# A new order of work in the keys' stage, and products of a tile of ones while the first weights load

## The chip, the cores and the metric

One Trainium2 chip, all 8 of its cores. Every core runs the same program on its own 128 of the 1024 tokens; no core sends anything to another. The time is the device time of the slowest core in microseconds (us).

## What is computed

The reference is one layer of a hybrid encoder on x (1024 tokens, 1024 columns): token mixing by gated linear attention and retention in chunks of 64, cross-attention into 256 memory tokens, and a squared-ReLU MLP with 4096 hidden columns, each on an RMS-normalised input and added to the residual, then a last norm. The change lies in what leads to the keys and gates of the mixing:

```
proj = rmsnorm(x, g) @ w_in            # gla q, k, v, low rank, gate; retention q, k, v, gate
log_a = log_sigmoid(g_lr @ w_gate + b_gate) / 16
bcum = cumsum(log_a within the chunk)
contrib = einsum(kc * exp(b_last - bcum), vc)      # added up over all earlier chunks
```

A core needs the state that all earlier tokens leave behind. So each core projects keys and low-rank gates for its own tile of 128 tokens (tile 0) and for the seven tiles before it (tiles 1 to 7; for tokens that don't exist, zeros), and only then goes on with its own tile.

## The kernel before

Every large product is made in three: each fp32 operand is split into a rounded high part (ScalarE, a copy to fp32r) and a remainder (VectorE, a subtraction), and TensorE multiplies high by high, high by low and low by high (L1407, L1408, L1409, the helper `three`). So each operand passes ScalarE and then VectorE before TensorE may have it. Five engine programs are written out by hand, each an ordered list; semaphores tie them, and an instruction that waits holds everything behind it on its engine.

**The keys' weights** come in five transfers (KEY_LOADS), as eight slices of 128 rows (kt 0 to 7), 528 columns each: 256 gla keys, 16 low-rank columns, 256 retention keys. ScalarE makes their high part with the norm's gain as scale, VectorE the low part (L1107).

**The keys' stage on TensorE** (`keys`, `turn_glr`, `gates`, `exponents`, `own_products`): `keys(n, kts)` makes six products per slice for tile n, 272 and 256 columns wide. First slices 0 to 3 of tile 0, slices 0 to 3 of tile 1, slices 4 to 7 of tile 0 (which ends with k_done 1), then tile 1's rest and tiles 2 to 7. Each slice of tile 0 waits for the high and low part of its weights. Within tile n stand, for tile n-1, `turn_glr` (transpose of the low-rank columns, L1443), `gates` (their product with w_gate, L1450), and `exponents` (L1459, L1463; the sum over later tokens of la, the log gate). From n = 4 on, `own_products(n-2)` follows tile n: one unit (1 MB of w_in, 512 rows by 512 columns) against the core's own tile, into bank PROJ_BANK. It needs the own tile multiplied by the gain, in high and low part: `scaled_hi` and `scaled_lo`, eight instructions each.

**On ScalarE** per tile: `xt_hi_of` (high part of a tile), `row_norm` (sum of squares and the norm's factor), `glr_of` (low-rank columns out of PSUM), `gate_ln` (three activations on the gates), `key_decay` (exp of the exponents), `k2_hi_of` (high part of the decayed keys), `split_to` (high part of a unit of weights), `project` (own product out of PSUM). `scaled_hi` (L714) stands here, between key_decay(1) and the split of the first unit, ahead of xt_hi_of(4).

**On VectorE** per tile: `glr_t_of`, `xt_lo_of`, `decayed_keys`, `log_gate` (makes la), `gate_sum`, `split_keys_lo`, `lo_to` (low part of units), and once `scaled_lo` (L1029) in step 3.

**Loads.** One queue, SyncE's: key weights and tiles 0 and 1 first, then h, the constants, tile 2, rows, tables, tile 3, and so on. Three slots hold tiles 1 to 7, so tile 4 is issued when tile 1's keys are done (k_done 2). Tile 0 is loaded a second time into own_x, since its low part had overwritten it (L567, behind tile 4's load).

Of the kernel before, what the change touches and what calls it, by code (L numbers as in the profile page):

```python
# [16 lines left out]
ALU = mybir.AluOpType  # L17
# [7 lines left out]
P = 128  # L25
# [121 lines left out]
KEY_LOADS = ((0, 1), (1, 2), (2, 4), (4, 6), (6, 8))  # L147

KEYS_AHEAD = 4

HALVES = slice(0, D // 2), slice(D // 2, D)

# [16 lines left out]
def build(nc, xt_in, xr_in, x_in, mem_in, w_in, wk_in, wg_in, consts_in, rope_in, gains_in, gfin_in, out):  # L169
    with ExitStack() as ctx:  # L170
# [345 lines left out]
        def _(sp):  # L516
# [44 lines left out]
            for n in range(XT_SLOTS + 1, TILES):  # L561
                if n == XT_SLOTS + 1:
                    load_rows(XT_SLOTS)
                load_xt(n)
                if n == XT_SLOTS + 1:
                    sp.wait_ge(k_done, 1)
                    sp.dma_start(own_x[:, :], xt_in[0, :, :]).then_inc(own_reloaded, 16)  # L567
                    load_unit(U_Q)
                load_rows(n)
                if XT_SLOTS + 1 < n < TILES:  # L570
                    load_unit(U_Q + n - XT_SLOTS - 1)
# [34 lines left out]
        def _(act):  # L606
# [104 lines left out]
                chain.done(A.activation(squared, rstd[:, n:n + 1], ACT.Square))  # L711
                copy(kdr[:, n, 0:HEADS], consts[:, C_KDEC + n * HEADS:C_KDEC + (n + 1) * HEADS], squared).then_inc(rstd_ready, 1)

            def scaled_hi():  # L714

                act.wait_ge(own_reloaded, 16)
                act.wait_ge(k_done, 1)
                for kt in range(KT):
                    c = slice(kt * P, (kt + 1) * P)
                    last = copy(a0_hi[:, c], own_x[:, c], gains[:, G_MIX + kt:G_MIX + kt + 1])  # L720
                last.then_inc(scaled_hi_ready, 1)

            def project(i, dst):

                act.wait_ge(proj_done, 2 * (i + 1))
                copy(dst, ps[:, PROJ_BANK, :], rstd[:, 0:1]).then_inc(proj_ready, 1)

            for n in range(TILES):
                if n == U_Q + 1 + U_LAG + 1:
                    project(0, q_own[:, :])  # L730
                if n >= 1:
                    gate_ln(n - 1)
                if n >= 3:
                    k2_hi_of(n - 2)
                if n == TILES - 2:
                    xf_hi_of(0)
                glr_of(n)
                if n == 0:
                    xt_hi_of(2)

                if n == TILES - 1:
                    project(1, gate[:, 0:512])
                if n >= 2:
                    key_decay(n - 1)
                if n == TILES - 1:
                    xf_hi_of(1)
                if n == 2:
                    scaled_hi()
                split_to(min(n + 1, U_VG))
                if 1 <= n < TILES - 2:  # L750
                    xt_hi_of(n + 2)
                if n + 1 < TILES:
                    row_norm(n + 1)
            k2_hi_of(TILES - 2)
            xf_hi_of(2)
            gate_ln(TILES - 1)
# [232 lines left out]
        def _(dve):  # L989
# [33 lines left out]
            def first_lo_of(i):  # L1023
# [2 lines left out]
                raw, hi, lo = (x[:, HALVES[i]] for x in xt_slot(1))  # L1026
                V.tensor_tensor(lo, raw, hi.bitcast(F32), ALU.subtract).then_inc(xt_lo_ready if i else first_half_lo, 1)

            def scaled_lo():  # L1029

                dve.wait_ge(scaled_hi_ready, 1)
                for kt in range(KT):
                    c = slice(kt * P, (kt + 1) * P)
                    last = V.scalar_tensor_tensor(a0_lo[:, c], own_x[:, c], gains[:, G_MIX + kt:G_MIX + kt + 1],  # L1034
                                                  a0_hi[:, c].bitcast(F32), ALU.mult, ALU.subtract)
                last.then_inc(scaled_lo_ready, 1)
# [73 lines left out]
                    first_lo_of(0)  # L1110
                    first_lo_of(1)
            dve.wait_ge(consts_loaded, 16)
            for n in range(TILES):
                if n >= 1:
                    glr_t_of(n - 1)
                if 1 <= n <= 3:
                    xt_lo_of(n + 1)
                if n == 1:
                    dve.wait_ge(tables_loaded, 32)
                if n >= 4:  # L1120
                    split_keys_lo(dve, V, n - 3)
                if n == 2 or n >= 4:
                    decayed_keys(n - 2)
                if n >= 1:
                    log_gate(n - 1)
                if n >= 3:
                    gate_sum(n - 1)
                if n == 2:
                    decayed_keys(1)
                if 4 <= n < TILES - 1:  # L1130
                    xt_lo_of(n + 1)
                if n == 3:
                    scaled_lo()
                lo_to(n)
            split_xf_lo(dve, V, 0)
            split_keys_lo(dve, V, TILES - 3)
            decayed_keys(TILES - 2)
            glr_t_of(TILES - 1)
# [260 lines left out]
        def _(pe):  # L1399
# [21 lines left out]

            LOWER, UPPER = range(HALF_KT), range(HALF_KT, KT)

            def keys(n, kts):

                _, hi, lo = xt_slot(n)
                for kt in kts:
                    if n == 0:
                        pe.wait_ge(wk_hi_ready, kt + 1)
                        pe.wait_ge(wk_lo_ready, kt + 1)  # L1430
                    t, w_h, w_l = slice(kt * P, (kt + 1) * P), key_part(w_hi, kt), key_part(w_lo, kt)
                    for bank, c in ((n % 3, slice(0, KEY_A)), (3 + n % 3, slice(KEY_A, KEY_COLS))):
                        last = three(ps[:, bank, 0:c.stop - c.start], hi[:, t], lo[:, t], w_h[:, c], w_l[:, c], kt == 0, kt == KT - 1)
# [42 lines left out]
                part(ps[:, PROJ_BANK, :], u, a0_hi, a0_lo, (LOWER, UPPER)[i], i == 0, i == 1).then_inc(proj_done, 1)  # L1476

            pe.wait_ge(fills, 1)
            def tile_ready(n):
                pe.wait_ge(xt_hi_ready, n + 1)  # L1480
                pe.wait_ge(xt_lo_ready, n + 1)
# [481 lines left out]
```

## Time and profile before

Three timed runs: 361.45 us median (360.65 to 362.19). The profile is of one execution of 361.42 us, on its slowest core, core 7.

| | us |
|---|---|
| time of the profiled execution | 361.42 |
| span of core 7 (first to last instruction) | 359.6 |
| spans of the eight cores | 355.8 to 359.6 |
| TensorE busy | 339.1 |
| VectorE, ScalarE busy | 250.3, 232.7 |
| ScalarE, high part of a unit, mean of one | 1.908, a start every 1.80 |
| ScalarE, tile's high part; high part of decayed keys; low-rank copy | 1.05; 0.62, a start every 0.52; 0.26 |
| ScalarE, the three activations of gate_ln | 0.37, 0.42, 0.42, together 1.25 |
| VectorE, low part of a unit, mean of one | 2.284 |
| VectorE, tile's low part; log_gate; gate_sum; glr_t | 1.21; 0.42; 0.42; 0.28 |

Times are from the span's start. An engine's row gives start, length, engine, line, operation, what is written from what, and in brackets the idle time ahead of it with what ended it. The rows of TensorE overlap: a product's modelled end lies behind the next one's start, so its pace is read from starts. One plain fp32 product is two records (x2).

### The profile page before, as it was taken

What the parts mean: (1) busy time and instruction counts of PE and PEld (TensorE: products, weight loads), DVE (VectorE), ACT (ScalarE), POOL (GpSimd) and SP (SyncE); (2) the same over time, 40 slices, a digit from 0 to 9 for tenths busy, and PEclk for the clock granted to TensorE, in tenths of its full rate; (3) what the DMA queues carried; (4) which work ended last, traced back from release to release, by engine and by line L of the source; (5) the groups of instructions that cost most, each with busy time, mean ns of one, the idle gap of its engine ahead of it and who ended that gap; (6) DMA issues with size and microseconds to landing.
All of it is one profiled execution on the core that took longest, in us unless ns stands there. A gap on an engine that the chain in (4) does not pass through costs nothing.

```text
span 359.6 us, 4835 instructions; the slowest of 8 cores (355.8 to 359.6 us)
## 1 busy us (share of the span) xinstructions
PE 339.1 (94%) x1872; PEld 287.5 (80%) x1872; DVE 250.3 (70%) x294; ACT 232.7 (65%) x336; POOL 9.6 (3%) x11
## 2 busy tenths in 40 slices
PE   0699889999999999999999999999999999999993
PEld 0699778898788888987999888888778888888882
DVE  1534287768578972864769858597797997977743
ACT  3557886676457643525668458476689977987722
POOL 0000000000000004500000000000000000000000
PEclk9999999999999999999999999999999999999998
DMA  7996977334930003055489995993999999999601
GB/s 151 311 315 209 312 269 235 117 104 124 323 151 2 1 0 118 12 223 233 179 256 299 310 347 188 285 358 125 299 310 342 347 334 352 337 301 347 243 1 58
DMA packets 13463, 79.36 MB, mean 221 GB/s; under 512 B 1632, under 2 KB 1792, under 8 KB 5376
## 3 DMA queue, kind: packets, MB, share of 16 engines
q1 hardware_dynamic: 13296, 79.03, 66.8%
q8 instruction: 15, 0.25, 0.2%
q14 instruction: 8, 0.07, 0.1%
q10 hardware_dynamic: 144, 0.02, 0.0%
HBM read 78.52 MB, written 0.52 MB: 220 GB/s over the span
## 4 chain that ended last, share of the span: by engine, by line
PE 90%; ACT 3%; DMA 3%; DVE 1%; issue 1%; SPq 0%; DVEq 0%; ACTq 0%
PE ps L1407 28%; PE ps L1409 27%; PE ps L1408 27%; PE ps L1567 3%; DMA w_raw<-wk_in 3%; PE ps L1450 1%; PE ps L1624 1%; PE ps L1628 1%; PE ps L1459 1%; ACT w_hi L612 1%; ACT a_hi L612 1%; DVE own_x_lo L1034 1%; PE ps L1463 1%; PE ps L1602 1%; PE ps L1615 0%
## 5 line engine op out<-in xcount | busy, mean ns | idle before, releaser
L1014 DVE TENSOR_TENSOR w_raw_lo<-w_raw,w_hi 128x2048 fp32r<-128x2048 f32 x61 | 137.4, 2284 | 14.4 <-ACT w_hi L612 14.4
L612 ACT ACTIVATE w_hi<-w_raw 128x2048 fp32r<-128x2048 f32 x62 | 116.5, 1908 | 9.3 <-DMA w_raw<-w_in 9.2
L1407 PE MATMUL ps<-w_hi,a_hi 128*128 128x512 f32 (+1 forms) x232 | 92.5, 399 | 11.4 <-DVE w_raw_lo L1107 11.1
L1408 PE MATMUL ps<-w_raw_lo,a_hi 128*128 128x512 f32 (+1 forms) x232 | 90.5, 390 | 0.0
L1407 PEld LDWEIGHTS ps<-w_hi,a_hi 128*128 128x128 f32 x232 | 44.6, 192 | 21.8 <-issue 10.3
L1409 PE MATMUL ps<-w_hi,own_x_lo 128*128 128x512 f32 (+2 forms) x136 | 52.9, 389 | 0.0
L1408 PEld LDWEIGHTS ps<-w_raw_lo,a_hi 128*128 128x128 f32 x232 | 44.8, 193 | 8.3
L1409 PE MATMUL ps<-w_hi,a_lo 128*128 128x512 f32 x96 | 37.7, 393 | 0.0
L1407 PE MATMUL ps<-w_hi,xt_hi 128*128 128x272 f32 x112 | 34.6, 309 | 1.6 <-issue 1.6
L1408 PE MATMUL ps<-w_raw_lo,xt_hi 128*128 128x272 f32 x112 | 32.3, 288 | 0.0
L1409 PE MATMUL ps<-w_hi,xt_raw_lo 128*128 128x272 f32 x112 | 32.2, 288 | 0.0
L1409 PEld LDWEIGHTS ps<-w_hi,own_x_lo 128*128 128x128 f32 x136 | 26.7, 196 | 5.4
L1407 PEld LDWEIGHTS ps<-w_hi,xt_hi 128*128 128x128 f32 x112 | 21.7, 194 | 4.2 <-issue 4.1
L1407 PE MATMUL ps<-k_hi,xf_hi 128*128 128x512 f32 x56 | 22.5, 402 | 0.0
L1409 PE MATMUL ps<-k_hi,xr_raw_lo 128*128 128x512 f32 x56 | 21.9, 390 | 0.0
L1408 PE MATMUL ps<-k_lo,xf_hi 128*128 128x512 f32 x56 | 21.9, 390 | 0.0
L1408 PEld LDWEIGHTS ps<-w_raw_lo,xt_hi 128*128 128x128 f32 x112 | 21.7, 194 | 0.1
L1409 PEld LDWEIGHTS ps<-w_hi,xt_raw_lo 128*128 128x128 f32 x112 | 21.6, 193 | 0.0
L1409 PEld LDWEIGHTS ps<-w_hi,a_lo 128*128 128x128 f32 x96 | 18.0, 188 | 4.2
L612 ACT ACTIVATE a_hi<-ps 128x512 fp32r<-128x512 f32 x14 | 8.3, 594 | 19.8 <-PE ps L1567 19.8
L1407 PE MATMUL ps<-mem_hi,w_hi 128*128 128x256 f32 x64 | 18.5, 288 | 0.0
L1409 PE MATMUL ps<-mem_hi,w_raw_lo 128*128 128x256 f32 x64 | 18.0, 281 | 0.0
(210 smaller groups left out, 534.8 us busy)
## 6 DMA issues: line engine op xcount, KB each, us to landing
w_raw<-w_in SPq DMA_DIRECT2D x62, 1024.0 KB, 11.8
xt_raw<-xt_in SPq DMA_DIRECT2D x7, 512.0 KB, 7.2
xr_raw<-xr_in SPq DMA_DIRECT2D x7, 512.0 KB, 10.6
w_raw<-wk_in SPq DMA_DIRECT2D x3, 528.0 KB, 12.2
mem_raw<-mem_in SPq DMA_DIRECT2D x1, 1024.0 KB, 5.1
w_raw<-wk_in SPq DMA_DIRECT2D x2, 264.0 KB, 6.7
own_x<-xt_in SPq DMA_DIRECT2D x2, 256.0 KB, 5.4
h<-x_in SPq DMA_DIRECT2D x1, 512.0 KB, 11.5
```

The costliest lines, as they stand in the source:

```text
L612: return A.activation(dst, src, ACT.Copy, scale=scale)
L1014: V.tensor_tensor(lo_of(u), raw_of(u), hi_of(u).bitcast(F32), ALU.subtract).then_inc(w_lo_ready, 1)
L1034: last = V.scalar_tensor_tensor(a0_lo[:, c], own_x[:, c], gains[:, G_MIX + kt:G_MIX + kt + 1], a0_hi[:, c].bitcast(F32), ALU.mult, ALU.sub ...
L1407: T.matmul(dst, a_hi, b_hi, start=start, stop=False)
L1408: T.matmul(dst, a_hi, b_lo, start=False, stop=False)
L1409: return T.matmul(dst, a_lo, b_hi, start=False, stop=stop)
L1450: T.matmul(ps[:, GATE_BANK, 0:GK_COLS], glr_t[0:GATE_ROWS, n % 2, :], wg[0:GATE_ROWS, :], start=True, stop=True).then_inc(z_done, 1)
L1459: last = T.matmul(dst, mixer_table(C_SUF, P), la_of(n), start=True, stop=n == 1)
L1463: last = T.matmul(dst, ones[:, :], la_sum[:, (n - 1) % 2, :], start=False, stop=True)
L1567: last = T.transpose(ps[:, bank, (col + b) * P:(col + b + 1) * P], src[:, b * P:(b + 1) * P], ident)
L1602: last = T.matmul(ps[:, bank, b * 2 * DV:(b + 1) * 2 * DV], src[0:CHUNK, b * P:(b + 1) * P], v_own[0:CHUNK, c:c + 2 * DV], start=True, sto ...
L1624: T.matmul(ps[:, bank, c], at[:, g * HEADS + hd, :], v_own[:, g * 512 + hd * DV:g * 512 + (hd + 1) * DV], start=True, stop=False, skip_gro ...
```

## The change

Four things are done. On SyncE the second load of own_x is issued ahead of tile 4's load and waits for tile 0's end alone. `scaled_hi` moves from ScalarE to VectorE, behind xt_lo_of(4). ScalarE's and VectorE's lists of the keys' stage are written in another order: on ScalarE xt_hi_of(n+2), row_norm(n+1) and gate_ln(n) come ahead of the split of the unit, k2_hi_of and glr_of behind it; on VectorE the tile's low part comes ahead of log_gate, and the first split_xf_lo ahead of the last lo_to. And TensorE multiplies `ones` by `ones` (128x128, plain fp32, into PROJ_BANK, never read): 18 times at the start, and 7, 4 and 1 times ahead of the waits for key slices 1, 2 and 3.

```diff
+ONES_BEFORE = {1: 7, 2: 4, 3: 1}
 # SyncE
                 if n == XT_SLOTS + 1:
                     load_rows(XT_SLOTS)
+                    sp.wait_ge(k_done, 1)
+                    sp.dma_start(own_x[:, :], xt_in[0, :, :]).then_inc(own_reloaded, 16)
                 load_xt(n)
                 if n == XT_SLOTS + 1:
-                    sp.wait_ge(k_done, 1)
-                    sp.dma_start(own_x[:, :], xt_in[0, :, :]).then_inc(own_reloaded, 16)
                     load_unit(U_Q)
 # ScalarE
-            for n in range(TILES):
-                if n == U_Q + 1 + U_LAG + 1:
-                    project(0, q_own[:, :])
-                if n >= 1:
-                    gate_ln(n - 1)
-                if n >= 3:
-                    k2_hi_of(n - 2)
-                if n == TILES - 2:
-                    xf_hi_of(0)
+            for n in range(2):
+                if n:
+                    gate_ln(0)
                 glr_of(n)
                 if n == 0:
                     xt_hi_of(2)
-
+                if n == 1:
+                    xt_hi_of(3)
+                row_norm(n + 1)
+            gate_ln(1)
+            glr_of(2)
+            xt_hi_of(4)
+            key_decay(1)
+            row_norm(3)
+            gate_ln(2)
+            split_to(3)
+            for n in range(3, TILES):
+                k2_hi_of(n - 2)
+                glr_of(n)
+                if n == U_Q + U_LAG + 1:
+                    project(0, q_own[:, :])
                 if n == TILES - 1:
                     project(1, gate[:, 0:512])
-                if n >= 2:
-                    key_decay(n - 1)
+                key_decay(n - 1)
+                if n == TILES - 2:
+                    xf_hi_of(0)
+                if n < TILES - 2:
+                    xt_hi_of(n + 2)
+                if n < TILES - 1:
+                    row_norm(n + 1)
                 if n == TILES - 1:
                     xf_hi_of(1)
-                if n == 2:
-                    scaled_hi()
+                if n < TILES - 1:
+                    gate_ln(n)
                 split_to(min(n + 1, U_VG))
-                if 1 <= n < TILES - 2:
-                    xt_hi_of(n + 2)
-                if n + 1 < TILES:
-                    row_norm(n + 1)
 # VectorE
+            def scaled_hi():
+                dve.wait_ge(own_reloaded, 16)
+                dve.wait_ge(k_done, 1)
+                for kt in range(KT):
+                    c = slice(kt * P, (kt + 1) * P)
+                    last = V.tensor_scalar(a0_hi[:, c], own_x[:, c], gains[:, G_MIX + kt:G_MIX + kt + 1], None, ALU.mult)
+                last.then_inc(scaled_hi_ready, 1)
...
+            glr_t_of(2)
+            xt_lo_of(4)
+            scaled_hi()
+            log_gate(2)
+            gate_sum(2)
+            scaled_lo()
+            lo_to(3)
+            for n in range(4, TILES):
+                glr_t_of(n - 1)
+                split_keys_lo(dve, V, n - 3)
+                decayed_keys(n - 2)
+                if n < TILES - 1:
                     xt_lo_of(n + 1)
-                if n == 3:
-                    scaled_lo()
+                log_gate(n - 1)
+                gate_sum(n - 1)
+                if n == TILES - 1:
+                    split_xf_lo(dve, V, 0)
                 lo_to(n)
-            split_xf_lo(dve, V, 0)
 # TensorE
+            def products_of_ones(count):
+                for _ in range(count):
+                    T.matmul(ps[:, PROJ_BANK, 0:P], ones[:, :], ones[:, :], start=True, stop=True)
...
                     if n == 0:
+                        products_of_ones(ONES_BEFORE.get(kt, 0))
                         pe.wait_ge(wk_hi_ready, kt + 1)
                         pe.wait_ge(wk_lo_ready, kt + 1)
...
             pe.wait_ge(fills, 1)
+            products_of_ones(18)
```

## Rows read from the trace of the kernel before

**Rows 1.** Spans and granted TensorE clock of the cores.
```profile
core 0: 355.8 us, clock 0.995
...
core 7: 359.6 us, clock 0.997
```

**Rows 2.** Page of core 7: busy us (share of the span) xinstructions.
```profile
PE 339.1 (94%) x1872; PEld 287.5 (80%) x1872; DVE 250.3 (70%) x294; ACT 232.7 (65%) x336; POOL 9.6 (3%) x11
```

**Rows 3.** Stage of core 7: length, busy PE, PEld, DVE, ACT, POOL; clock, DMA share, GB/s.
```profile
60.00:340.00 280.00, 279.66 (x1514) 234.58 (x1514) 211.22 (x230) 187.31 (x249) 9.10 (x5) 1.00 0.67 226
```

**Rows 4.** TensorE of core 7 in order of time, 36 to 54 us.
```profile
36.18 0.60 PE L1459 MATMUL ps<-la_sum,tables 128*128 128x256 f32 x2
...
41.79 0.28 PE L1409 MATMUL ps<-w_hi,xt_raw_lo 128*128 128x256 f32 x1
43.64 0.36 PE L1407 MATMUL ps<-w_hi,xt_hi 128*128 128x272 f32 x1 [1.56 <-issue]
...
46.13 0.70 PE L1459 MATMUL ps<-la,tables 128*128 128x256 f32 x2 [0.80 <-DVE la L1049]
...
51.08 0.69 PE L1450 MATMUL ps<-wg,glr_t 32*128 32x256 f32 x2 [0.82 <-DVE glr_t L1065]
...
53.27 0.39 PE L1407 MATMUL ps<-w_hi,a_hi 128*128 128x512 f32 x1
```

**Rows 5.** TensorE of core 7 in order of time, 8 to 24 us.
```profile
8.39 0.56 PE L1407 MATMUL ps<-w_hi,a_hi 128*128 128x272 f32 x1 [8.39 <-DVE w_raw_lo L1107]
...
12.04 0.57 PE L1407 MATMUL ps<-w_hi,a_hi 128*128 128x272 f32 x1 [2.00 <-DVE w_raw_lo L1107]
...
14.43 0.57 PE L1407 MATMUL ps<-w_hi,a_hi 128*128 128x272 f32 x1 [0.72 <-DVE w_raw_lo L1107]
...
17.21 0.43 PE L1407 MATMUL ps<-w_hi,xt_hi 128*128 128x272 f32 x1
...
19.63 0.29 PE L1409 MATMUL ps<-w_hi,xt_raw_lo 128*128 128x256 f32 x1
...
21.22 0.29 PE L1407 MATMUL ps<-w_hi,a_hi 128*128 128x272 f32 x1
...
24.13 0.28 PE L1407 MATMUL ps<-w_hi,xt_hi 128*128 128x272 f32 x1
```

**Rows 6.** ScalarE of core 7 in order of time, 29 to 43 us.
```profile
29.88 1.06 ACT L612 ACTIVATE xt_hi<-xt_raw 128x1024 fp32r<-128x1024 f32 x1 [0.84 <-DMA xt_raw<-xt_in]
...
33.27 0.38 ACT L655 ACTIVATE ln_t<-ps 128x256 f32<-128x256 f32 x1 [0.16 <-PE ps L1450]
...
37.09 2.44 ACT L612 ACTIVATE a_hi<-own_x,gains 128x128 fp32r<-128x128 f32 x8
...
41.24 1.04 ACT L612 ACTIVATE xt_hi<-xt_raw 128x1024 fp32r<-128x1024 f32 x1
```

**Rows 7.** VectorE of core 7 in order of time, 34 to 51 us.
```profile
34.58 0.42 DVE L1049 SCALAR_TENSOR_TENSOR la_sum<-ps,ln_t 128x256 f32<-128x256 f32 x1 [1.20 <-ACT ln_t L657]
...
46.45 2.19 DVE L1034 SCALAR_TENSOR_TENSOR own_x_lo<-own_x,gains,a_hi 128x128 fp32r<-128x128 f32 x8
48.56 2.28 DVE L1014 TENSOR_TENSOR w_raw_lo<-w_raw,w_hi 128x2048 fp32r<-128x2048 f32 x1
```

**Rows 8.** Tile 4's load (issued at 28.15 us): from issue to landing.
```profile
DMA to landing us min/median/max: 5.5/5.5/5.5
```

**Rows 9.** VectorE of core 7, the diagonal for the memory's norm.
```profile
175.94 0.48 DVE L1237 TENSOR_SCALAR diag<-consts,stat 128x128 f32<-128x128 f32 x2
```

**Rows 10.** TensorE of core 7, two plain fp32 products with ones (four records).
```profile
178.75 0.60 PE L1679 MATMUL ps<-diag,ones 128*128 128x128 f32 x4
```

**Rows 11.** VectorE of core 7 in order of time, 15 to 20 us.
```profile
15.34 1.29 DVE L1027 TENSOR_TENSOR xt_raw_lo<-xt_raw,xt_hi 128x512 fp32r<-128x512 f32 x2 [0.37 <-ACT xt_hi L612]
17.00 2.81 DVE L1107 SCALAR_TENSOR_TENSOR w_raw_lo<-w_raw,gains,w_hi 128x528 fp32r<-128x528 f32 x4 [0.38 <-ACT w_hi L612]
```

**Rows 12.** One us of core 3, columns as in rows 3.
```profile
43.00:44.00 1.00, 1.00 (x7) 1.00 (x5) 0.06 (x1) 0.94 (x4) 0.00 (x0) 0.50 1.03 303
```

More of the change, by code:

```diff
@@ L712, in row_norm @@
                 copy(kdr[:, n, 0:HEADS], consts[:, C_KDEC + n * HEADS:C_KDEC + (n + 1) * HEADS], squared).then_inc(rstd_ready, 1)
[L714 to L721, printed above, removed]
             def project(i, dst):
@@ L1112, in _ @@
             dve.wait_ge(consts_loaded, 16)
-            for n in range(TILES):
+            for n in range(3):
                 if n >= 1:
                     glr_t_of(n - 1)
-                if 1 <= n <= 3:
                     xt_lo_of(n + 1)
@@ L1119, in _ @@
                     dve.wait_ge(tables_loaded, 32)
[L1120 to L1123, printed above, removed]
+                if n == 2:
+                    decayed_keys(0)
                 if n >= 1:
                     log_gate(n - 1)
-                if n >= 3:
-                    gate_sum(n - 1)
                 if n == 2:
                     decayed_keys(1)
-                if 4 <= n < TILES - 1:
+            glr_t_of(2)
[10 more added lines that the diff above has]
+                if n < TILES - 1:
                     xt_lo_of(n + 1)
-                if n == 3:
-                    scaled_lo()
+                log_gate(n - 1)
+                gate_sum(n - 1)
+                if n == TILES - 1:
+                    split_xf_lo(dve, V, 0)
                 lo_to(n)
-            split_xf_lo(dve, V, 0)
             split_keys_lo(dve, V, TILES - 3)
```

## The prediction

> **What bounds the kernel now.** I read the spans of the eight cores first, then busy time by stage, then TensorE in order of time, and last the ScalarE, VectorE and queue rows beside each of its pauses. The slowest core, core 7, spans 359.6 us [rows 1]; the execution's own time is 361.42 us, so 1.82 us lie around the span. The three timed runs have their median at 361.45, the same within 0.03. TensorE is busy for 339.1 us [rows 2], and between 60 and 340 us for 279.66 of 280 [rows 3]. What is won before 60 us therefore moves everything behind it, and nothing else can absorb it: the stream of weights later on is released by TensorE's own progress. All that matters is when TensorE arrives at 53.27 us, where the first own product (L1407, 512 columns) starts [rows 4].
>
> Before that the reader sees two losses. First, TensorE starts a key product at 8.39, pauses 2.00 us before 12.04 and 0.72 before 14.43, and then runs at half pace: 12 starts take 2.78 us from 14.43 to 17.21, 0.23 each, which for 256 to 272 columns is the 1.2 GHz level, and from 19.63 on 13 products take 1.59 us to 21.22, 0.122 each, the 2.4 GHz level [rows 5]. The spacing is what tells the level here. Second, TensorE is idle 1.56, 0.80 and 0.82 us before 43.64, 46.13 and 51.08 [rows 4].
>
> **The change, part by part.** *The new order.* Before 43.64 it is tile 4's low part that is late; its high part is only made at 41.24 [rows 6], behind eight scaled copies (37.09, 2.44 us) and a unit's split. Before 46.13 it is la, before 51.08 the turned low-rank tile [rows 4], which stands on VectorE behind the scaled low parts (46.45, 2.19 us) and a unit's low part (48.56, 2.28 us) [rows 7]. The idle is counted from modelled ends: 41.79 is the last start, the next would have come at 41.91, and came at 43.64, so 1.73 us and not 1.56 are lost, and 0.16 more each at the other two [rows 4]. The three cost 1.56 + 0.80 + 0.82 + 3 x 0.16 = 3.66 us.
>
> The new ScalarE list puts xt_hi(4) right behind glr_of(2), so it starts near 34.6, right behind la(1)'s Ln and one small copy, instead of 41.24, the eight copies go to VectorE, and gate_ln(n) goes ahead of the unit's split. What can be late next? (a) The transfer of tile 4: issued at 28.15 (behind tile 1's last product), landed 5.5 us later, at 33.65 [rows 8]. Now own_x is issued ahead of it, on tile 0's end instead of tile 1's. That puts 512 KB ahead of it, but both are released earlier, so I take 34 to 35 for tile 4; ScalarE asks for it at 34.6. The reload itself had landed by 37.09 without a wait even when issued behind tile 4, and is now first read near 38.4; the unit and the row load behind it keep their order. (b) VectorE's new scaled_hi: no such fp32r copy from a reloaded tile stands in the trace; nearest are two 128x128 tensor_scalar of 0.48 us together [rows 9], 0.20 from start to start, 8 of them 1.7 us; the upper bound is the scaled_lo rate, 2.19 us for eight, the lower none below 8 x 0.14 = 1.1 (half the 0.28 of one). I take 1.7, by the like operation. They fall where VectorE has nothing else until ScalarE's Ln of tile 2, some 1.4 us behind gates(2). (c) With TensorE 1.3 us ahead (below), gates(2) end at 39.0 and VectorE has log_gate(2) at 40.4 and then 0.45 + 0.35 + 2.19 + 2.28 + 0.28 of work to the turned tile 3, done at 45.9. TensorE wanted it at 50.1 (51.08 less the 0.98 of pause), now 1.3 and the two earlier pauses (1.73, 0.96) sooner, at 46.1. That leaves 0.2 in hand, too little to count on. Price: 0.1 us, between 0 and 0.8. (d) gate_ln(n) waits for the gates' product with the split queued behind it, and k2_hi and glr_of behind that: by the table of the profile section 1.25 + 1.80 + 0.52 + 0.26 = 3.8 us from the gates to glr. In tile 4 glr is there at 39.1 + 3.8 = 42.9, wanted two slices (1.46) ahead of 46.1, at 44.6; in tiles 5 to 7 the own products (2.8 us) and exponents (0.9) give more room. Nothing. project(0) one step earlier and project(1) where it was wait for products that key_decay waits for too; split_xf_lo(0) ahead of the last unit comes 2 us earlier and the unit 2 us later, with as much in hand: nothing. The new order gives 3.66 - 0.1 = 3.5 us.
>
> *The products of ones.* They are plain fp32, each two records. Four such records of 128x128 take 0.60 us with a last one of 0.27 [rows 10], so 0.11 per start and 0.22 us per product at the high clock; at the low one twice that, 0.43. The first 18 need only the fill of ones (about 1 us): all slow they would end at 8.8, half of them fast at 7; the first weights are there at 8.39, and the next only at 12.04, so a delay of 0.4 costs nothing. Before slice 1, the 7 take 1.5 us fast, 3.0 slow, where the pause is 2.9 behind a fast slice; before slice 2, 4 take 0.9 or 1.7 in a pause of 1.7; before slice 3, one takes 0.2 to 0.4. On core 7 the rise came at about 19.6, behind 7.6 us of work with one pause of 0.72 [rows 5]; as much from 1 us on gives 8.6, so I take it as high from slice 0's end on and still at 14.43.
>
> What does that save? Slices 2 and 3 then end at 14.43 + 2 x 0.73 = 15.9, plus one product of ones, 16.1. The half low part of tile 1 is there at about 16.0 (15.34 + half of 1.29) [rows 11]. Four slices to 19.0; tile 0's upper four, whose last low part is there at 19.81, to 21.95, where it was 24.13 [rows 5]: 2.2 us. But it is not all kept. Tile 3's transfer lands when ScalarE starts on it at 29.88 after a wait on the DMA, and ScalarE's list from there to gate_ln(1) is unchanged; it waited only 0.16 us for TensorE at 33.27 [rows 6]. So la(1), done at 34.58 + 0.42 = 35.00 [rows 7], can come only 0.16 earlier, at 34.85, and exponents(1), which ran at 36.18 [rows 4], cannot run before 34.9. Of 2.2 us, 1.3 remain, between 0 (clock not held) and 2.2 (tile 3 lands earlier). Tile 3's load was issued long before and doesn't move.
>
> Sum: 3.5 + 1.3 = 4.8 us, so the first own product starts at 53.27 - 4.8, about 48.4; 361.42 - 4.8 = 356.6 us.
>
> The Trainium skill has a rule against early dense work on all cores. Its page "TensorE: Matmul & The Clock Gate" (section "Seeing it yourself", its note on the peak-current limiter) says that a die goes to 13/16 of the clock some microseconds after a third core starts dense products. By it the time would be that of rival (4). The trace disagrees: all eight cores run the same dense program, and the granted clock over the span is 0.995 on core 0 and 0.997 on core 7 [rows 1].
>
> **Rivals.** (1) *The clock is not held, or its gain is hidden.* On core 3 the clock was at 0.50 from 43 to 44 us [rows 12] after a pause in TensorE. The fast products of ones leave about 1.4 us of pause before 12.04 on core 7, and more on a core whose slice 1 is later. If it falls there, slices 2 and 3 run slow again and the keys' start is where it was. Against: in the trace of core 7 a pause of 1.73 us left it high. Only the order counts: 361.42 - 3.5 = 357.9 us. (2) *A stall comes back.* Tile 4 lands at 37 instead of 34 to 35, or scaled_hi takes 2.2, and the turned tile is late by 1 to 2 us. For: own_x is ahead of tile 4 now. Against: both start earlier. 361.42 - 4.8 + 1.8 = 358.4. That the order moves the stall without shortening it at all would leave the products' 1.3: 360.1. (3) *Slower: a unit of weights lands late and holds glr.* ScalarE's split_to waits for the unit's transfer with k2_hi and glr_of queued behind it, and TensorE's turn_glr waits for glr. In tile 4 glr has 1.7 us in hand (42.9 against 44.6), and in tiles 5 to 7 about 3, so it decides from where ScalarE gets the unit 1.7 to 3 us later than it asks for it. If each of four units is 5 us late, tile 4 loses 3.3 and three others 2 each: 361.42 - 4.8 + 9.3 = 365.9. For: the queue behind ScalarE is new. Against: none of TensorE's pauses on core 7 is put down to these units [rows 4], and each is issued earlier now. (4) The clock of the die falls under the dense load, which starts 7 us sooner: 339.1 x 3/16 x 16/13 = 78 us more, 440; nothing in the clock rows speaks for it.
>
> **How the numbers follow.** My forecast 0.63, (1) 0.18, (2) 0.10 at 358.4 and 0.04 near 360.1, (3) 0.04, (4) 0.01. The predicted time is 356.6. Own range: 355.5 (all of the 2.2 us kept) to 357.4. The range for 8 in 10 goes from 355.3 to 358.6, which takes in rival (1) and the first half of (2). A measurement of this kernel tells about 0.5%, 1.8 us, from no change: the forecast, (1) and the first half of (2), plus a little of the rest, lie beyond it: faster 0.90. Within 0.5%: 0.06. Slower: 0.04.
>
> **What would show it.** Right: TensorE has products from about 1 us; key slices 2 and on start 0.12 us apart from 14.4 us; tile 0 ends near 22; exponents(1) starts near 34.9 directly behind la; no pause over 0.3 us between 36 and 53; the first own product starts near 48.4 instead of 53.27. Wrong: starts 0.22 apart after 14.43 (clock); exponents(1) at 34 (tile 3 wasn't the limit) or at 36; a pause before turn_glr or gates(3) (list); w_hi waiting on w_in in ScalarE's rows (rival 3). If the first own product comes 4.8 us earlier and the end does not, my reading that nothing behind 60 us absorbs it is wrong.

## The result, and where the time went

The changed kernel takes 356.55 us (median of 4 runs, 356.26 to 356.70), the kernel before 361.36 (median of 4, 360.65 to 362.19): a ratio of 0.9865 [0.9843, 0.9887]. Forecast were 356.6 us. The two halves of the change carried shares that the forecast had not given them, as the runs below show. Six executions with cores of one die at granted clocks down to 0.81 took 382 to 405 us and enter no figure below; they are among the 60 of kernels with products of ones, the 65 of kernels without had none, and no run says whether that is chance.

Spans and granted TensorE clock of the cores, changed kernel, answering [rows 1]:

```profile
core 0: 352.3 us, clock 0.994
...
core 4: 354.8 us, clock 0.990
...
core 7: 353.9 us, clock 0.995
```

The slowest core is now core 4. Core 7, on which the prediction was worked out, went from 359.6 to 353.9, 5.7 us; core 4 from 358.7 to 354.8, 3.9 us; core 0 from 355.8 to 352.3, 3.5 us. The page of core 4, busy time and the chain that ended last [rows 2]:

```profile
PE 345.4 (97%) x1932; PEld 294.6 (83%) x1932; DVE 252.4 (71%) x302; ACT 230.9 (65%) x328; POOL 9.6 (3%) x11
...
PE 95%; DMA 2%; ACT 1%; DVE 0%; SPq 0%; issue 0%; DVEq 0%; ACTq 0%
```

Two stages of core 4, columns as in [rows 3]:

```profile
0.00:20.00 20.00, 16.90 (x107) 16.74 (x108) 8.47 (x12) 9.56 (x13) 0.50 (x6) 0.91 0.88 241
60.00:340.00 280.00, 279.65 (x1503) 234.28 (x1502) 212.86 (x225) 186.96 (x241) 9.11 (x5) 1.00 0.68 224
```

The long stage is what it was (279.66 busy on core 7 before, 279.65 on core 4 now), so everything was won ahead of 60 us. But in the first 20 us the granted clock of this core is 0.91; on core 7 it is 1.00. That 1.00 is to be read with care. Core 7 of the kernel before has it too, in the same stage, although its starts from 14.43 on were 0.23 us apart [rows 5]:

```profile
0.00:20.00 20.00, 8.89 (x38) 8.39 (x39) 8.47 (x12) 9.64 (x13) 0.50 (x6) 1.00 0.87 241
```

So in these traces the granted clock shows where the pace fell after a rise, and not the half pace before the first rise; that is read from the starts.

TensorE of core 7, changed kernel, in order of time, answering [rows 5] and [rows 4] (L1425 is the former L1407, L1445 the ones, L1468 turn_glr, L1475 the gates, L1484 the exponents):

```profile
0.99 6.45 PE L1445 MATMUL ps<-ones 128*128 128x128 f32 x36 [0.99 <-POOL ones L592]
7.20 0.37 PE L1425 MATMUL ps<-w_hi,a_hi 128*128 128x272 f32 x1
...
8.01 1.73 PE L1445 MATMUL ps<-ones 128*128 128x128 f32 x14
11.30 0.36 PE L1425 MATMUL ps<-w_hi,a_hi 128*128 128x272 f32 x1 [1.56 <-DVE w_raw_lo L1118]
...
13.41 0.36 PE L1425 MATMUL ps<-w_hi,a_hi 128*128 128x272 f32 x1 [0.25 <-DVE w_raw_lo L1118]
...
16.15 0.37 PE L1425 MATMUL ps<-w_hi,xt_hi 128*128 128x272 f32 x1 [0.83 <-DVE xt_raw_lo L1029]
...
34.10 0.60 PE L1484 MATMUL ps<-la_sum,tables 128*128 128x256 f32 x2
...
43.61 0.27 PE L1468 MATMUL ps<-consts,glr 128*32 128x128 f32 x1
...
45.25 0.69 PE L1475 MATMUL ps<-wg,glr_t 32*128 32x256 f32 x2
...
47.44 0.39 PE L1425 MATMUL ps<-w_hi,a_hi 128*128 128x512 f32 x1
```

No key row shown has the 0.57 us of the slow starts [rows 5] any more; exponents(1) come at 34.10 instead of 36.18, and none of the later rows carries idle time. From exponents(1) to the first own product are 13.34 us, before 17.09 [rows 4]. That difference, 3.7 us, is the same on every core: 13.34 to 13.41 now, 17.07 to 17.10 before (17.64 on core 3, where the clock fell, [rows 12]).

The same engine on core 4:

```profile
0.99 6.91 PE L1445 MATMUL ps<-ones 128*128 128x128 f32 x36 [0.99 <-POOL ones L592]
7.65 0.37 PE L1425 MATMUL ps<-w_hi,a_hi 128*128 128x272 f32 x1
...
8.47 1.73 PE L1445 MATMUL ps<-ones 128*128 128x128 f32 x14
12.29 0.36 PE L1425 MATMUL ps<-w_hi,a_hi 128*128 128x272 f32 x1 [2.10 <-DVE w_raw_lo L1118]
...
12.75 0.28 PE L1425 MATMUL ps<-w_hi,a_hi 128*128 128x256 f32 x1
12.87 0.28 PE L1426 MATMUL ps<-w_raw_lo,a_hi 128*128 128x256 f32 x1
...
13.10 1.68 PE L1445 MATMUL ps<-ones 128*128 128x128 f32 x8
14.43 0.57 PE L1425 MATMUL ps<-w_hi,a_hi 128*128 128x272 f32 x1
14.80 0.43 PE L1426 MATMUL ps<-w_raw_lo,a_hi 128*128 128x272 f32 x1
15.03 0.43 PE L1427 MATMUL ps<-w_hi,own_x_lo 128*128 128x272 f32 x1
...
16.17 0.57 PE L1425 MATMUL ps<-w_hi,a_hi 128*128 128x272 f32 x1
...
16.77 0.29 PE L1427 MATMUL ps<-w_hi,own_x_lo 128*128 128x272 f32 x1
...
35.11 0.60 PE L1484 MATMUL ps<-la_sum,tables 128*128 128x256 f32 x2
...
48.45 0.39 PE L1425 MATMUL ps<-w_hi,a_hi 128*128 128x512 f32 x1
```

The clock is high in slice 0 (0.37 us long). Slice 1 lands late on this core, TensorE is idle for 2.10 us before it, and one slice later the four products of ones take 1.68 us instead of 1.05 and the starts are 0.23 apart: 1.2 GHz until about 16.7. Exponents(1) stand at 35.11, which is where core 4 had them before the change too, so its gain arose behind them: from there to the first own product it is 3.75 us shorter, which is the order's part.

### The profile page after: what moved, and what is told of

Its sections match the earlier page's. It is cut to its first block, busy times and chain, and to the rows that moved or that the text cites. A ratio compares the mean times of both kernels' runs of the same rounds, so it can differ in the third digit from the quotient of the medians.

```text
span 354.8 us, 4955 instructions; the slowest of 8 cores (352.2 to 354.8 us)
## 1 busy us (share of the span) xinstructions
PE 345.4 (97%) x1932; PEld 294.6 (83%) x1932; DVE 252.4 (71%) x302; ACT 230.9 (65%) x328; POOL 9.6 (3%) x11
## 4 chain that ended last, share of the span: by engine, by line
PE 95%; DMA 2%; ACT 1%; DVE 0%; SPq 0%; issue 0%; DVEq 0%; ACTq 0%
PE ps L1425 29%; PE ps L1427 28%; PE ps L1426 28%; PE ps L1594 3%; DMA w_raw<-wk_in 2%; PE ps L1475 1%; PE ps L1651 1%; PE ps L1484 1%; PE ps L1655 1%; PE ps L1488 1%; PE ps L1629 1%; PE ps L1445 1%; PE ps L1642 0%; PE ps L1468 0%; SPq L548 0%
## 5 line engine op out<-in xcount | busy, mean ns | idle before, releaser
L1425 PE MATMUL ps<-w_hi,a_hi 128*128 128x512 f32 (+1 forms) x232 | 91.8, 396 | 2.4 <-DVE w_raw_lo L1118 2.1
L1425 PEld LDWEIGHTS ps<-w_hi,a_hi 128*128 128x128 f32 x232 | 44.0, 190 | 12.5 <-ACT w_hi L614 2.3
L1427 PE MATMUL ps<-w_hi,own_x_lo 128*128 128x512 f32 (+2 forms) x136 | 52.0, 383 | 0.0
L1425 PE MATMUL ps<-w_hi,xt_hi 128*128 128x272 f32 x112 | 34.0, 303 | 0.0
L1427 PEld LDWEIGHTS ps<-w_hi,own_x_lo 128*128 128x128 f32 x136 | 25.9, 191 | 5.3
L1425 PEld LDWEIGHTS ps<-w_hi,xt_hi 128*128 128x128 f32 x112 | 21.1, 189 | 2.5 <-issue 2.3
L1425 PE MATMUL ps<-k_hi,xf_hi 128*128 128x512 f32 x56 | 22.5, 402 | 0.0
L1425 PE MATMUL ps<-mem_hi,w_hi 128*128 128x256 f32 x64 | 18.5, 288 | 0.0
```

What stands on the lines that cost most here:

```text
L1425: T.matmul(dst, a_hi, b_hi, start=start, stop=False)
L1427: return T.matmul(dst, a_lo, b_hi, start=False, stop=stop)
```

## Experiments

The ratios are of the runs to those of the kernel before on the same chip. "Core mean" is the mean span over all cores and runs of a kernel, "longest" the mean over the runs of the slowest core's span; a core is called low where its granted clock over the span is 0.993 or less. That counts falls of the clock, not a late first rise.

### The two halves apart

The order alone, run twice:

```diff
-ONES_BEFORE = {1: 7, 2: 4, 3: 1}
+ONES_BEFORE = {}
             pe.wait_ge(fills, 1)
-            products_of_ones(18)
```

> The changed kernel without any product of ones: the new order alone. Theory A (the forecast's sum): the order is worth 3.5 to 3.9 us (three pauses of TensorE, 3.66 us), so 357.6 to 357.9 where the kernel before takes 361.4; no pause over 0.3 us between 36 and 60 us, and the first slices at half pace until 15 to 19.5 us. Theory B (the gain is mostly the clock's): the order is worth under 2 us, 359.5 or more.

Measured: 0.989 [0.9873, 0.9906], core mean 353.88, longest 354.98, no core low. No pause of TensorE between 24 and 60 us on any core.

> The order alone again, beside the changed kernel. By both theories 3.7 to 4.0 us under the kernel before (pauses of TensorE at the keys' stage), ratio 0.989.

Measured: 0.9895 [0.988, 0.991], core mean 353.73, longest 355.05, no core low.

The ones alone, in the kernel before:

```diff
+                        products_of_ones(ONES_BEFORE.get(kt, 0))
                         pe.wait_ge(wk_hi_ready, kt + 1)
...
             pe.wait_ge(fills, 1)
+            products_of_ones(18)
```

> The kernel before with the products of ones (18, 7, 4, 1) and nothing else. Theory A: the clock's gain of 0 to 2.2 us by core, on the slowest core about 1 us: 359.9 to 360.6, and the three pauses of TensorE between 40 and 52 us stand as before. Theory B: 358.0 or less. Theory C (the two need each other, since in the old order ScalarE's list is what TensorE meets anyway): no difference to before, within 0.4 us.

Measured: 0.9996 [0.998, 1.0012], core mean 356.90, longest 358.68. The three pauses stand on seven cores of its profile; on core 7 the first is 2.13 us and the clock falls behind it. 15 of 88 cores were low, and those spanned 358.20 against 356.63 of the others; the longest core was a low one in 7 of 11 runs. The kernel before had 357.72 and 358.93 in the same comparison: the mean core wins 0.8 us, the slowest 0.25, and the time nothing that can be measured.

The changed kernel again, next to the second run of the order:

> The changed kernel itself, to stand beside the order alone on the same chip in the same rounds. Theory A (as forecast): the products of ones are worth about 1 us on the slowest core, so this is 0.8 to 1.3 us under the order alone. Theory B (after the first four runs: the clock falls in the pause on just the core whose weights come late, and that core is the slowest): 0 to 0.5 us under the order alone.

Measured: 0.9884 [0.9859, 0.9908], core mean 353.09, longest 354.75. 6 of 48 cores were low, at 354.98 against 352.82. What the ones add to the order is 353.73 - 353.09 = 0.6 us on the mean core and 355.05 - 354.75 = 0.3 on the slowest; by ratio 0.4 us with overlapping intervals, which can't be told from nothing: the slowest core's span went from 353.2 to 355.8 over the six runs of the changed kernel. The order is worth 3.8 to 4.0 us by its two ratios.

### Was tile 3's transfer the limit?

The prediction held back 0.9 us of the ones for it. Tile 3's load is issued ahead of the tables:

```diff
             load_rows(1)
+            load_xt(3)
             sp.dma_start(tables[:, :], ...)
             sp.dma_start(rope_t[:, :, :, :], rope_in).then_inc(tables_loaded, 16)
-            for n in range(3, XT_SLOTS + 1):
-                load_rows(n - 1)
-                load_xt(n)
+            load_rows(2)
```

> The changed kernel with tile 3's load issued ahead of the tables and of rows 2, two transfers (0.7 MB) and one (0.5 MB) sooner. Theory A (the forecast: tile 3's landing holds exponents(1) back): TensorE comes to exponents(1) up to 0.9 us earlier on the late cores and the time falls by 0.3 to 0.9 us, to about 355.9. Theory B (TensorE itself is what exponents(1) waits for; ScalarE's wait on the transfer is hidden): no difference to the changed kernel, within 0.3 us.

Measured: 0.9882 [0.9859, 0.9906], core mean 353.15, longest 354.75, against 353.09 and 354.75 in the repeat of the changed kernel on another chip. The early load did what it was for: tile 3 landed at 22.9 to 25.0 us on the eight cores, where it was 27.3 to 29.2 in the changed kernel, and ScalarE no longer waited for it on any. Next to nothing was held back: in the changed kernel la(1) is late for exponents(1) only on cores 0 and 3, by 0.10 and 0.02 us. The rows of its core 7 say the same. ScalarE of core 7 in order of time:

```profile
27.80 1.06 ACT L614 ACTIVATE xt_hi<-xt_raw 128x1024 fp32r<-128x1024 f32 x1 [0.81 <-DMA xt_raw<-xt_in]
...
31.19 0.39 ACT L657 ACTIVATE ln_t<-ps 128x256 f32<-128x256 f32 x1 [0.15 <-PE ps L1475]
...
33.02 1.05 ACT L614 ACTIVATE xt_hi<-xt_raw 128x1024 fp32r<-128x1024 f32 x1
...
39.57 1.90 ACT L614 ACTIVATE w_hi<-w_raw 128x2048 fp32r<-128x2048 f32 x1
41.37 0.61 ACT L614 ACTIVATE k_hi<-k 128x512 fp32r<-128x512 f32 x1
41.89 0.26 ACT L614 ACTIVATE glr<-ps,rstd 128x16 f32<-128x16 f32 x1
42.36 0.39 ACT L675 ACTIVATE ee<-ps 128x256 f32<-128x256 f32 x1 [0.20 <-PE ps L1488]
```

ScalarE waits for tile 3 here too, but until 27.80 and not 29.88 [rows 6]. The landing is that of this execution: on the other seven cores tile 3 landed at 27.3 to 28.9 us before and 27.3 to 29.2 after, so the 29.88 on which the bound rested was the latest of eight. What does set the start of exponents(1) is the weights: in six of the eight cores of this profile they come 18.66 to 18.83 us behind the start of slice 3, on core 7 1.0 later, for the pause before 16.15, and on core 4 18.94 behind a slice 3 that itself ran slow.

### The clock: fewer and more products of ones

Only the 18 at the start:

```diff
-ONES_BEFORE = {1: 7, 2: 4, 3: 1}
+ONES_BEFORE = {}
```

> The changed kernel with the 18 products of ones at the start but none in the pauses before slices 1, 2 and 3. Theory A (the products in the pauses keep the clock up): the clock rises before slice 0 and falls again on most cores in the pause before slice 1, so slices 2 and 3 run with starts 0.22 us apart; time near that of the order alone, within 0.5 us (357.2 to 358). Theory B (the start's products are enough): as the changed kernel, 356.5.

Measured: 0.9889 [0.9873, 0.9904], core mean 353.67, longest 354.98, as the order alone. 33 of 40 cores were low. The early rise is lost again on seven of the eight cores of its profile: slice 1 is slow on three (0.44 to 0.57 us long), slice 2 or 3 on the other four.

More of them in the pauses:

```diff
-ONES_BEFORE = {1: 7, 2: 4, 3: 1}
+ONES_BEFORE = {1: 13, 2: 7, 3: 1}
```

> The changed kernel with 13 instead of 7 products of ones before slice 1 and 7 instead of 4 before slice 2 (at the high clock 2.8 and 1.5 us). Theory B: the clock no longer falls on a late core, starts stay 0.12 us apart from slice 2 on in all eight cores, exponents(1) comes 19.6 us behind slice 2's start everywhere, and the time is 0.4 to 1.0 us under the changed kernel. Theory C (the added products stand in the way of slices whose weights are there): 0.3 to 1 us over it.

Measured: 0.9872 [0.9856, 0.9887], core mean 353.39, longest 354.20. Of 32 cores none was low: the clock is held everywhere. Against the repeat of the changed kernel on the same chip the longest core is 0.55 us shorter and the mean core 0.3 longer. But slice 2 starts 2.3 us behind slice 1 on every core, 0.73 for the slice and 1.57 for the 7 products, where the next kernel shows the weights there 1.2 to 1.8 us behind it on seven cores. The 13 fit, the 7 are in the way.

Hence 13 before slice 1, and 2 before slice 2:

```diff
-ONES_BEFORE = {1: 7, 2: 4, 3: 1}
+ONES_BEFORE = {1: 13, 2: 2}
```

> The changed kernel with 18 products of ones at the start, 13 before slice 1, 2 before slice 2, none before slice 3. Theory B (the clock falls in the pause before slice 1 on a late core, and there alone it matters): no core with starts 0.22 us apart behind slice 1, the longest core 0.5 to 1 us shorter than in the changed kernel; against 13 and 7 products slice 2 starts up to 0.6 us sooner where its weights are there: 355.6 to 356.1, ratio near 0.986. Theory C (two products don't bridge the pause before slice 2): low clock on some cores again, 356.6.

Measured: **355.17 us** (354.59 to 355.55), 0.9845 [0.9828, 0.9863], core mean 352.52, longest 353.25, no core low. By ratio that is 1.4 us less than the repeat of the changed kernel, whose interval it just touches, and 0.7 less than the changed kernel's first 0.9865; the longest cores are 1.5 us shorter than in the repeat, the mean core 0.6. Against the order alone (0.989 and 0.9895) the intervals are apart: with these counts the products of ones are worth 1.6 to 1.8 us, each ratio being taken on its own chip. TensorE of core 6 in order of time:

```profile
8.65 3.06 PE L1445 MATMUL ps<-ones 128*128 128x128 f32 x26
11.47 0.37 PE L1425 MATMUL ps<-w_hi,a_hi 128*128 128x272 f32 x1
...
12.29 0.61 PE L1445 MATMUL ps<-ones 128*128 128x128 f32 x4
12.65 0.37 PE L1425 MATMUL ps<-w_hi,a_hi 128*128 128x272 f32 x1
```

The pause before slice 1 is full, and 0.37 us is the fast length in both slices. On the others there are up to 1.2 us of pause left before slices 1 or 2, and all stay at the high clock. This version has the lowest median and ratio of all that ran.

The same with slices 2 and 3 loaded one by one, so that slice 2 may land sooner:

```diff
-KEY_LOADS = ((0, 1), (1, 2), (2, 4), (4, 6), (6, 8))
+KEY_LOADS = ((0, 1), (1, 2), (2, 3), (3, 4), (4, 6), (6, 8))
```

> The same with the third key load (slices 2 and 3, 528 KB) cut into two of 264 KB. Theory B (with the clock held, exponents(1) comes 19.6 us behind slice 2's start, so the landing of slice 2 sets the end): slice 2 lands some 0.8 us sooner, slice 3 when it did; what counts is then slice 3, so 0.3 to 0.7 us under the uncut one. Theory C (the transfers share the 16 engines, or ScalarE and VectorE are what is late): no difference within 0.2 us.

Measured: 0.9874 [0.9848, 0.9899], core mean 353.31: no gain, rather 0.8 us lost on the mean core, with overlapping intervals of the ratios. Slice 2 does come 1.15 to 1.18 us behind slice 1 on six cores, but what follows it isn't there sooner: ScalarE waits 0.47 to 1.83 us for tile 1's transfer on all eight cores, and on six of them TensorE then waits 0.37 to 1.76 us for tile 1's low part, where the uncut load's profile has under 0.2. TensorE of core 6, the slowest (356.4 us, clock 0.993), in order of time:

```profile
13.89 0.37 PE L1425 MATMUL ps<-w_hi,a_hi 128*128 128x272 f32 x1
...
16.63 0.41 PE L1425 MATMUL ps<-w_hi,xt_hi 128*128 128x272 f32 x1 [1.76 <-DVE xt_raw_lo L1029]
16.83 0.43 PE L1426 MATMUL ps<-w_raw_lo,xt_hi 128*128 128x272 f32 x1
```

TensorE has run ahead of tile 1's low part, idles 1.76 us, and goes on at 1.2 GHz until about 20; exponents(1) come at 36.10, the latest of all cores of this profile.

### The parts of the order

`scaled_hi` back on ScalarE, behind gate_ln(2), all else as changed:

```diff
 # ScalarE
             gate_ln(2)
+            scaled_hi()
             split_to(3)
 # VectorE
             xt_lo_of(4)
-            scaled_hi()
             log_gate(2)
```

> The changed kernel with the eight scaled copies back on ScalarE, behind gate_ln(2) and ahead of the unit's split. Theory A (the order of the lists is what counts, and the copies must not stand in front of glr_of(3)): ScalarE's split, k2_hi and glr_of(3) come 2.4 us later, glr_of(3) at 45.3 where turn_glr wants it at 44.6, and scaled_lo and the unit's low part end later on VectorE: a pause of 0.7 to 2.5 us before turn_glr(3), gates(3) or the first own product, and 357.3 to 359 in all. Theory B (the move to VectorE is worth nothing): as the changed kernel within 0.3 us.

Measured: 0.9906 [0.9889, 0.9923], core mean 354.20, 1.1 us over the changed kernel's. One pause on every core. TensorE of core 4:

```profile
44.77 0.27 PE L1468 MATMUL ps<-consts,glr 128*32 128x128 f32 x1 [1.12 <-ACT ee L675]
```

The eight copies stand ahead of the split of the unit, of k2_hi and of glr_of on ScalarE. glr is done at 44.36 and ee behind it at 44.62; turn_glr waits for both, and both are late. From exponents(1) to the first own product it is 14.75 us (14.82 on core 6), 1.4 more than the changed kernel's 13.34. So their move to VectorE is worth 1.1 us on the mean core, 0.8 on the slowest and by ratio (overlapping intervals), a part that the prediction had not priced by itself. The rest of the order's 3.8 to 4.0 us, 2.4 to 2.9, is the rewritten lists, which no run takes apart further.

The second load of own_x back behind tile 4's, all else as changed:

```diff
                     load_rows(XT_SLOTS)
-                    sp.wait_ge(k_done, 1)
-                    sp.dma_start(own_x[:, :], xt_in[0, :, :]).then_inc(own_reloaded, 16)
                 load_xt(n)
                 if n == XT_SLOTS + 1:
+                    sp.wait_ge(k_done, 1)
+                    sp.dma_start(own_x[:, :], xt_in[0, :, :]).then_inc(own_reloaded, 16)
                     load_unit(U_Q)
```

> The changed kernel with own_x's second load behind tile 4's again, as in the kernel before. Both theories of the forecast: own_x is first read near 38 us and lands by 35, tile 4 lands before ScalarE asks for it: no difference to the changed kernel, within 0.4 us, no pause of TensorE between 24 and 60 us. If instead scaled_hi on VectorE waits for own_x, log_gate(2) behind it is late and a pause stands before exponents(2).

Measured: 0.9898 [0.9877, 0.9919], core mean 353.11 against 353.09 of the changed kernel in the comparison before. The mean core does not notice. The longest were 355.12 on average, with a low core as the longest in 2 of 4 runs, which is the clock again. On one core of its profile (core 4) TensorE pauses 0.50 us before 31.07, for VectorE's k_own, where no pause was expected.

One move alone, in the kernel before: tile 4's high part ahead of the eight copies, the pause of 1.56 us attacked and nothing else:

```diff
                 if n == 2:
+                    xt_hi_of(n + 2)
                     scaled_hi()
                 split_to(min(n + 1, U_VG))
-                if 1 <= n < TILES - 2:
+                if 1 <= n < TILES - 2 and n != 2:
                     xt_hi_of(n + 2)
```

> The kernel before with one edit: xt_hi_of(4) stands ahead of scaled_hi and the unit's split on ScalarE. Theory A (each pause has its own cause, as the forecast's sum took it): the pause before tile 4 (1.73 us with its modelled ends) goes, the pauses before exponents(2) and gates(3) stay at 0.8 to 1.0 each: 359.0. Theory B (they share one: VectorE's and ScalarE's chains are late by more than the first pause, which covers them): the pause moves to la and glr_t, which grow by what the first one loses, and the time is over 360.2.

Measured: 1.0026 [1.0014, 1.0038], slower by 0.9 us. TensorE of core 2 in order of time:

```profile
44.46 0.70 PE L1460 MATMUL ps<-la,tables 128*128 128x256 f32 x2 [2.60 <-DVE la L1050]
```

ScalarE of core 2:

```profile
36.38 2.44 ACT L612 ACTIVATE a_hi<-own_x,gains 128x128 fp32r<-128x128 f32 x8
38.72 1.91 ACT L612 ACTIVATE w_hi<-w_raw 128x2048 fp32r<-128x2048 f32 x1
40.52 1.05 ACT L708 ACTIVATE gate<-xr_raw 128x1024 f32<-128x1024 f32 x1
...
43.53 0.42 ACT L657 ACTIVATE ln_t<-ln_t 128x256 f32<-128x256 f32 x1
```

The pause before tile 4 is gone, and the one before exponents(2) has grown from 0.80 to 2.60, on all eight cores. gate_ln(2) stands behind copies, unit and norm on ScalarE, ends at 43.95, and la waits for it. TensorE needs tile 4 and la from one list; to move one item ahead makes the next one late by as much. The third pause did not join them. TensorE of core 3, where the clock held:

```profile
48.61 0.69 PE L1451 MATMUL ps<-wg,glr_t 32*128 32x256 f32 x2 [0.80 <-DVE glr_t L1066]
```

It stands as it was, behind VectorE's scaled low parts and unit, which take longer from la to the turned tile than TensorE's own work does. In addition 61 of 80 cores were low. On cores 3 and 6, where the clock held, exponents(1) to the first own product take 17.09 us, exactly as before; on the six where it fell after the pause of 2.60, 17.55 to 17.81.

## Why the prediction was right in its sum and not in its parts

- **Nothing behind 60 us absorbs it.** Right: 279.65 of 280 us busy, and the spans are shorter by what the first own product is earlier, within 0.4 us on each core (core 4: 3.75 and 3.9; core 7: 5.83 and 5.7).
- **The order, 3.5 us.** Right in mechanism, low by 0.3 to 0.5: 3.8 and 4.0 by the two comparisons, 3.7 by the starts. The 0.1 for the turned low-rank tile was not paid. VectorE of core 7 in order of time, answering [rows 7]:

```profile
37.65 1.64 DVE L1037 TENSOR_SCALAR a_hi<-own_x,gains 128x128 fp32r<-128x128 f32 x8
...
39.70 0.42 DVE L1060 SCALAR_TENSOR_TENSOR la<-ps,ln_t 128x256 f32<-128x256 f32 x1 [0.41 <-ACT ln_t L659]
...
44.81 0.27 DVE L1076 COPY glr_t<-ps 32x128 f32<-32x128 f32 x1
```

  The eight copies take 1.64 us, forecast 1.7 from the two of the diagonal [rows 9]; they end before the Ln of tile 2, as forecast. The turned tile is done at 45.08 and TensorE wants it at 45.25: 0.17 us in hand, forecast 0.2.
- **That the three pauses may be summed.** The sum was right, as the whole list was moved; its terms are not prices of single causes. The single move showed the first two to be one delay of ScalarE's list, which comes out at whichever wait is next: removing the first alone gained nothing. The third (0.80 us with the clock held) has VectorE's list as its cause, as the prediction had it, and went because la came earlier: from la's start to the turned tile VectorE takes 5.38 us in both kernels.
- **Tile 4 (a) and the list (d).** It had landed by 33.02, when ScalarE took it without a wait, where I had 34 to 35. From the gates' product (37.65 to 38.34) to glr (42.15) are 3.8 us, as worked out, 1.5 ahead of turn_glr at 43.61, where I had 1.7. But turn_glr waits for ee as well, which the prediction left out and which is done at 42.75, so 0.9 are in hand. Rival (3), a unit that holds glr, was not seen: w_hi at 39.57 has no wait on a DMA, nor has any split of a unit before 75 us on the eight cores.
- **The ones, 1.3 us.** This is the term that failed. Its small steps held: 18 products took 5.75 to 7.14 us, the clock was high in slice 0 on every core, earlier than the 8.6 that I had, seven products 1.73, four 1.05, and core 7 gained 2.1 us at exponents(1), the 2.2 of the sum without its limit. The agreement is in part luck: slice 2 started 1.0 us sooner than in the execution before, and TensorE then waited 0.83 us for tile 1's low part, so tile 1 began at 16.15, where the sum had 16.1. Measured on the slowest core are 0.3 us (354.75 against 355.05), by ratio 0.4 with overlapping intervals, and the ones alone nothing (0.9996). Three things were wrong.
  - *The limit by tile 3.* I took its landing time of one execution for a fixed one, and it was the latest of eight. The early load changed nothing, and core 7 had its exponents at 34.10, below my bound of 34.9. The chain itself is real: with the fitted counts la(1) holds exponents(1) back on four cores, by 0.1 us at most.
  - *One core for all.* The 2.2 us were core 7's, the worst of one execution. Core 0 had exponents(1) at 32.45 before and has them at 32.40 now: where slices land early, the clock had risen by itself, on core 0 at about 14.1 us and on core 7 at 19.6.
  - *The counts.* Rival (1) was not an alternative to the forecast but part of it. I wrote that 1.4 us of pause stay before 12.04 and more on a core whose slice 1 is later, and gave it 0.18 as if it held for all cores or for none. It held for about 1 core in 9 (3 of 32 in the result, 6 of 48 in the repeat, 5 of 48 with the early load), 1.4 to 2.2 us longer than the others. Such a core was the longest in 3 of the 4 runs of the result and in 4 of the other 12. Seven products at 0.22 fill 1.5 us; they would fill the 3 us pause only at the slow pace, which by then is over. 13 leave at most 1.2 us of it, and with 13 none of 64 cores was low while the load was uncut (1 of 40 with it cut, behind the wait for tile 1). So the mechanism of this term was right and its counts wrong: with 13 and 2 the products of ones are worth 1.6 to 1.8 us over the order alone.
- **Rival (4).** In the executions compared here the changed kernel's cores had granted clocks of 0.990 to 0.999 over their spans: in them it did not occur. The Trainium skill, "TensorE: Matmul & The Clock Gate", section "Seeing it yourself", has a die go to 13/16 of the clock under dense products on three cores. By that rule, as an estimate from the page's figure, 78 us would have been added, and these executions show none of it. (The 440 of the prediction leaves out the 4.8 us of its own sum; with them it is 435.)

So of the 4.8 us measured, 3.8 to 4.0 are the order's and 0.8 to 1.0 are left for the ones, a difference taken between chips; in the repeat on one chip the whole was 4.2 us and the ones' part 0.4. Said were 3.5 and 1.3: two errors of opposite sign met in the sum. That they met within 0.1 us was luck; by the repeat the sum was 0.6 us too high.

**Open.** When the key slices land differs from one core and execution to the next by 1 to 3 us (slice 1 starts between 10.14 and 12.94 in the changed kernel's profile), and no run here says why. That the split load lost 0.8 us on the mean core is measured; the wait for tile 1's low part explains why it gained nothing, and on core 6 a loss, but not the whole. The 1.56 us before tile 4 [rows 4] carry "issue" as their releaser. That they are ScalarE's list is read from VectorE's row of core 7, kernel before, and from the single move, which took them away:

```profile
42.31 1.23 DVE L1041 TENSOR_TENSOR xt_raw_lo<-xt_raw,xt_hi 128x1024 fp32r<-128x1024 f32 x1 [3.65 <-ACT xt_hi L612]
```

The low part waits 3.65 us for ScalarE's high part and ends at 43.54, 0.1 us before TensorE goes on.

## To carry to other kernels

Where several pauses of one engine hang on one list of another, move the whole list, not one item: the single move made the kernel slower. Work that only keeps the clock up is to be counted at the pace that it has once the clock is up: here too little of it left some cores low, and too much stood in the way of weights that had landed. And a gain that differs from core to core is to be priced on the core that will then be the slowest, over several executions, not on the one that is slowest now.

## What the runs showed of the hardware

- Pauses of 2.10 us (core 4, changed kernel) and 2.60 us (the single move, six cores) were followed by starts at 0.22 to 0.23 us, 1.2 GHz; one of 1.76 us (the split load, core 6) was too. Pauses of 1.56 us (core 7, changed kernel; before tile 4 [rows 4]), of 2.60 (the single move, cores 3 and 6) and of 2.64 (the early load, core 7, before slice 1) were not. The length of a single pause does not decide it in these rows.
- The fall can show with a delay: after the pause of 2.10 us slice 1 still ran with starts 0.12 to 0.13 apart, and only what came behind it was slow.
- Plain fp32 products of a constant tile bring the clock up before the first slice is ready: 18 of them from 1.0 us on, and slice 0 ran at 2.4 GHz on all eight cores (its first product 0.36 to 0.37 us long), where that product had 0.56 to 0.57 us before [rows 5].
- The granted clock read 1.00 in a stage whose products started 0.23 us apart, ahead of their first rise (core 7, kernel before).
- An fp32r copy with a scale, 128x128, took VectorE 1.64 us for eight and ScalarE 2.44.
